# A gated recurrence moved between the units of the gates' projection, in a two-layer decoder trunk

## The edit

The input projections are put in another order, and the recurrence has no stage of its own. `forgetting_stage` projects the queries, the forget logits, the branch's gate and the values (three "fm" tiles and a "tm" tile), and works out `b`. `gates_stage` projects the gates (24 units) and computes the recurrence in between: TensorE runs level i behind unit 2i, the products between chunks behind unit 18, the outputs behind 19, the sums behind 20 and the spread behind 21; the other engines' steps stand in their own loops over the same units. The levels use one set of four psum banks in place of two. A further linear stage then projects the five other tiles (four "fm", one "tm"). `Linear` takes a kind for each tile. Buffers lie in other places, some on the other side of the memory. Steps not shown (`take`, `blend`, `inter`, `outputs`, `sums`, `spread`, `finish`, ...) do what `hgrn_stage` did in the same words.

```diff
+        w_hi, w_lo = self.shaped(self.hi[q % 2], t), self.shaped(self.lo[q % 2], t)
+        if self.kinds[t] == "fm":
+            if t and self.kinds[t - 1] == "fm":
                 pe.wait_ge(self.s["evac_done"], (t - 1) * 4 + q + 1)
+            elif t:
+                pe.wait_ge(self.s["evac_done"], (t - 1) * 4)
...
+def forgetting_stage(nc, m, l, gain, weights, act, psum, copy, z, k, following):
+
+
+
+
+    with ExitStack() as ctx, stage(nc, *LINEAR_SEMS, *Norm.SEMS, "first_unit", "dve_step", "f_ready", "log_done", "summed", weights=weights) as s:
         norm = Norm(nc, ctx, m, s, m.X, TB, [gain], [act], psum)
-        lin = Linear(nc, ctx, s, "fm", weights, act, TB, T, psum, norm)
+        lin = Linear(nc, ctx, s, ("fm", "fm", "fm", "tm"), weights, act, TB, T, psum, norm)
...
+                    if n == 12:
+                        a.wait_ge(s["f_ready"], 1)
+                        a.activation(f2(z), f2(z), ACT.Ln).then_inc(s["log_done"], 1)
...
+                    if n == 8:
...
+                    elif n >= 14:
+                        v.wait_ge(s["log_done"], 1)
+                        for h in (2 * n - 28, 2 * n - 27):
+                            for c in range(TB):
+                                x = z[:, h, c * P:(c + 1) * P]
+                                v.tensor_tensor_scan(x, m.ones[:], x, 0.0, ALU.mult, ALU.add).then_inc(s["summed"], 1)
...
-def hgrn_stage(nc, m, l, q, b, g, k, vtm, out, psum, io, sm):
...
+def gates_stage(nc, m, l, weights, h, sm, q, b, g, k, vtm, out, psum, io, following):
...
+    NL, NU = len(LEVELS), 24
+    level_at = {2 * i: i for i in range(NL + 1)}
+    INTER, OUT, SUMS, SPREAD = 18, 19, 20, 21
+    held_back = {*range(2, 2 * NL + 1, 2), 2 * NL + 1}
...
+                lin.sync(sp, following, rest_tile)
...
+                def level(i):
+                    if i:
+                        pe.wait_ge(s["mix_ready"], i)
+                    for x in range(H):
+                        if i:
+                            pe.wait_ge(s["level_taken"], H * (i - 1) + x + 1)
+                        for c in range(TB):
+                            cs = slice(c * P, (c + 1) * P)
+                            lhs, rhs = (k, q) if i == 0 else (mix[(i - 1) % 2], mix[(i - 1) % 2])
+                            mm = matmul(head(x)[:, cs], lhs[:, x, cs], rhs[:, x, cs], start=True, stop=True)
+                        mm.then_inc(s["mm_done"], 1)
...
+                for n in range(NU):
+                    lin.unit(pe, n // 4, n // 4 % 2, n < 8, n % 4)
+                    if n in level_at:
+                        level(level_at[n])
+                    elif n == INTER:
+                        inter()
+                    elif n == OUT:
+                        outputs()
+                    elif n == SUMS:
+                        sums()
+                    elif n == SPREAD:
+                        spread()
...
+                gone = 0
+                for n in range(NU):
+                    t, x = divmod(n, 4)
+                    lin.high(a, t, t % 2, t < 2, x)
+                    if n in level_at and n:
+                        grow(n // 2 - 1)
+                    elif n == 2 * NL + 1:
+                        grow_ends()
+                    elif n == INTER + 2:
+                        inter_out()
+                    elif n == OUT + 2:
+                        outputs_out()
+                    elif n == SUMS + 2:
+                        a.wait_ge(s["root_in"], 1)
+                        a.activation(root[0:HC, :], root[0:HC, :], ACT.Sqrt).then_inc(s["root_done"], 1)
+                    if n not in held_back:
+                        for done in range(gone, n):
+                            lin.block_out(a, done // 4, done // 4 % 2, done % 4, copy)
+                        gone = n
...
+                for n in range(NU):
+                    t, x = divmod(n, 4)
+                    lin.low(v, t, t % 2, t < 2, x)
+                    if n in level_at and n:
+                        if n == 2:
+                            v.wait_ge(s["masks_in"], 16)
+                        take(n // 2 - 1)
+                        blend(n // 2 - 1)
+                    elif n == 2 * NL + 2:
+                        take(NL)
+                        last_keys()
+                    elif n == 2 * NL + 3:
+                        last_queries()
+                    elif n == 2 * NL + 4:
+                        beyond()
+                    elif n == SUMS + 2:
+                        roots()
+                finish()
...
+        tm = early.enter_context(buffer(nc, "tm", [P, 2 * TB, W], F32, "right"))
+        with ExitStack() as ctx:
+            raw = two_tiles(nc, ctx, "right")
+            h = ctx.enter_context(hi_lo(nc, "hT", [P, KD, T], "right"))
+            w_first = Weights(m, raw, 0, 4, lambda t: tile_at(io["w_fm"], l * 7 + t) if t < 3 else tile_at(io["w_tm"], l * 2))
+            w_gate = Weights(m, raw, 1, 6, lambda t: tile_at(io["w_gate"], l * 6 + t))
+            w_second = Weights(m, raw, 0, 5, lambda t: tile_at(io["w_tm"], l * 2 + 1) if t == 3 else tile_at(io["w_fm"], l * 7 + (3, 4, 5, None, 6)[t]))
...
-            with hi_lo(nc, "hT", [P, KD, T]) as h, ExitStack() as ctx:
-                raw = two_tiles(nc, ctx)
-                w_fm = Weights(m, raw, 0, 7, lambda t: tile_at(io["w_fm"], l * 7 + t))
-                w_tm = Weights(m, raw, 1, 2, lambda t: tile_at(io["w_tm"], l * 2 + t))
-                normed_stage(nc, m, sm[:, 0:KD], w_fm, h, psum, fm_out, following=w_tm)
-                w_gate = Weights(m, raw, 0, 6, lambda t: tile_at(io["w_gate"], l * 6 + t))
-                linear_stage(nc, "tm", w_tm, h, 4, T, psum, copy_to(a, tm), following=w_gate)
-                gates_stage(nc, m, l, w_gate, h, sm, part(fm, 1), kk, m.rest_dram, psum)
-
-            hgrn_stage(nc, m, l, part(fm, 0), part(fm, 1), part(fm, 2), kk, part(tm, 0), part(fm, 0), psum, io, sm)
...
+            forgetting_stage(nc, m, l, sm[:, 0:KD], w_first, h, psum, first_out, four(first, 1), four(tm, 0), w_gate)
+            gates_stage(nc, m, l, w_gate, h, sm, four(first, 0), four(first, 1), four(first, 2), four(tm, 0), four(tm, 1), four(first, 0), psum, io, w_second)
+            second = later.enter_context(buffer(nc, "second", [P, 16, T], F32))
+
+            def second_out(t, b, bank):
+                return a.copy(tm[:, TB + b, :] if t == 3 else second[:, (0, 1, 2, None, 3)[t] * 4 + b, :], bank)
+
+            linear_stage(nc, ("fm", "fm", "fm", "tm", "fm"), w_second, h, TB, T, psum, second_out)
```

More of the change, by code:

```diff
@@ L75, with buffer @@
 _pool = []
-def buffer(nc, name, shape, dtype):
-    return nc.sbuf_tensor(f"{name}_{next(_serial)}", shape, dtype)
+def buffer(nc, name, shape, dtype, side=None):
+    return nc.sbuf_tensor(f"{name}_{next(_serial)}", shape, dtype, side=side)
 @contextmanager
@@ L202, in start, with two_tiles @@
             self.load(sp, p, p)
-def two_tiles(nc, ctx):
-    return [ctx.enter_context(buffer(nc, f"w{i}", [P, KD, W], F32)) for i in range(2)]
+def two_tiles(nc, ctx, side=None):
+    return [ctx.enter_context(buffer(nc, f"w{i}", [P, KD, W], F32, side)) for i in range(2)]
 class Linear:
     def __init__(self, nc, ctx, s, kind, weights, act, nb, N, psum, norm=None):
-        self.nc, self.s, self.kind, self.n, self.weights, self.norm = nc, s, kind, weights.n, weights, norm
+        self.nc, self.s, self.n, self.weights, self.norm = nc, s, weights.n, weights, norm
+        self.kinds = (kind,) * weights.n if isinstance(kind, str) else kind
         self.act, self.nb, self.N, self.ps = act, nb, N, psum
@@ L285, in unit @@
             for b in range(self.nb):
-                if q == 0 and not first:
+                if q == 0 and t >= 2 and self.kinds[t - 2] == "tm":
                     pe.wait_ge(self.s["evac_done"], (t - 2) * self.nb + b + 1)
@@ L320, in blocks_behind @@
             return
-        if self.kind == "fm" and q:
+        if t and (q == 0 if self.kinds[t - 1] == "fm" else q < self.nb):
+            self.block_out(eng, t - 1, 1 - p, q if self.kinds[t - 1] == "tm" else 3, copy)
+        if self.kinds[t] == "fm" and q:
             self.block_out(eng, t, p, q - 1, copy)
[L323 to L327, removed]
     def last_blocks(self, eng, copy):
         if copy is not None:
-            for b in range(3 if self.kind == "fm" else 0, self.nb):
+            for b in range(3 if self.kinds[-1] == "fm" else 0, self.nb):
                 self.block_out(eng, self.n - 1, (self.n - 1) % 2, b, copy)
@@ L517, in norm_stage @@
             block.tensor(norm.turns)
-def normed_stage(nc, m, gain, weights, act, psum, copy, following=None, ahead=None):
-    with ExitStack() as ctx, stage(nc, *LINEAR_SEMS, *Norm.SEMS, "first_unit", weights=weights) as s:
+def forgetting_stage(nc, m, l, gain, weights, act, psum, copy, z, k, following):
+    with ExitStack() as ctx, stage(nc, *LINEAR_SEMS, *Norm.SEMS, "first_unit", "dve_step", "f_ready", "log_done", "summed", weights=weights) as s:
```

(197 more changed lines are left out.)

221 lines of the change are left out of this document (30 added, 191 removed).

## What the kernel has to compute

```python
h = rmsnorm(x, norm_mix[l])
proj = h @ w_in[l]
hg_q, hg_f, hg_i, hg_g, s5_u, rt_q, rt_k, rt_v, rt_g, gate_logits = jnp.split(proj, split_at, axis=-1)
o_hg = hgrn2(hg_q, hg_f, hg_i, hg_g, lower_bounds[l], hgrn_norm[l])
o_s5 = s5(s5_u, ...)
o_rt = retention(rt_q, rt_k, rt_v, rt_g, positions)
gates = jax.nn.sigmoid(gate_logits + b_gate[l]).reshape(bsz, length, N_BRANCH, d)

def hgrn2(q, f_logit, inp, gate, lb, norm_g):
    f = lbf + (1.0 - lbf) * jax.nn.sigmoid(z)
    log_f = jnp.log(jnp.clip(f, HG_F_MIN, 1.0))
    k = (1.0 - lbf) * jax.nn.sigmoid(-z)
    b = jnp.cumsum(log_f)                      # within a chunk
    att[t, s] = sum_d q[t, d] * exp(b[t, d] - b[s, d]) * k[s, d]      # s <= t
    o = att @ v + what earlier chunks left     # then a norm of each head, times silu(gate)
```

## Baseline

| | us |
|---|---|
| median of three | 4890.12 (4889.72 to 4899.02) |
| the profiled execution, its own time | 4890.06 |
| its span | 4888.3 |
| TensorE busy | 4478.0 (92%) |
| VectorE busy | 2703.9 (55%) |
| ScalarE busy | 1695.1 (35%) |
| GpSimd busy | 712.8 (15%) |
| granted TensorE clock, mean | 0.961 |

### One profiled run, no edit

The page is one execution under the profiler, slowest core; times in us unless marked ns, Lnnn a source line. Parts: engine busy times, 40 slices in busy tenths (PEclk is TensorE's granted clock), DMA queues, the critical chain, the costliest instruction groups (busy, mean ns, idle before and its releaser), DMA issues. The chain is left out here.

```text
span 4888.3 us, 54415 instructions
## 1 busy us (share of the span) xinstructions
PE 4478.0 (92%) x21288; PEld 3646.2 (75%) x21288; DVE 2703.9 (55%) x4831; ACT 1695.1 (35%) x2131; POOL 712.8 (15%) x564
## 2 busy tenths in 40 slices
PE   5699878899999999988989996899999999999998
PEld 4577766767888888766777775676778888887776
DVE  6522444536755532799873226353677454258887
ACT  3323322333335542332323232323333455233333
POOL 0000210000000000554530003000000000035564
PEclk9899988999999999999999998999999999999999
DMA  4322113311445664887982222322234566479997
GB/s 177 149 104 104 56 72 121 112 61 61 147 142 186 201 202 155 324 298 280 344 315 110 80 112 84 92 73 86 91 109 142 166 204 202 159 279 341 344 346 267
DMA packets 349247, 842.86 MB, mean 172 GB/s; under 512 B 31296, under 2 KB 191808, under 8 KB 333632
## 3 DMA queue, kind: packets, MB, share of 16 engines
q1 hardware_dynamic: 303936, 705.00, 41.2%
q0 software_dynamic: 45056, 134.38, 7.3%
HBM read 683.56 MB, written 151.52 MB: 171 GB/s over the span
## 5 line engine op out<-in xcount | busy, mean ns | idle before, releaser
L2107 DVE TENSOR_TENSOR ul<-u,uh 128x1024 fp32r<-128x1024 f32 x256 | 313.4, 1224 | 735.6 <-ACT uh L2035 734.9
L1964 POOL DMA_INDIRECT pick_d<-gelu_of_dots,pick x256 | 280.0, 1094 | 2982.6 <-DMA gelu_of_dots<-ge 2572.4
L2009 PE MATMUL psum<-vh,ah 128*128 128x512 f32 x1536 | 487.3, 399 | 80.8 <-DVE al L2238 80.5
L307 DVE TENSOR_TENSOR w_lo<-w,w_hi 128x1024 fp32r<-128x1024 f32 x168 | 205.2, 1224 | 626.6 <-ACT w_hi L302 625.5
L1977 PE MATMUL psum<-h_lo,uh 128*128 128x512 f32 x2048 | 516.3, 394 | 12.2 <-DVE ul L2107 12.2
L1977 PE MATMUL psum<-h_hi,ul 128*128 128x512 f32 x2048 | 508.2, 390 | 0.0
L1977 PE MATMUL psum<-h_hi,uh 128*128 128x512 f32 x2048 | 505.8, 389 | 0.0
L2009 PE MATMUL psum<-vl,ah 128*128 128x512 f32 x1536 | 481.7, 395 | 0.0
L2009 PE MATMUL psum<-vh,al 128*128 128x512 f32 x1536 | 479.3, 394 | 0.0
L2066 ACT CAST vh<-v 128x1024 fp32r<-128x1024 f32 x256 | 268.6, 1049 | 536.6 <-PE psum L2009 463.3
L1977 PEld LDWEIGHTS psum<-h_lo,uh 128*128 128x128 f32 x2048 | 382.0, 189 | 90.7 <-DVE ul L2107 13.4
(11 more groups left out here) (439 smaller groups left out, 6642.8 us busy)
## 6 DMA issues: line engine op xcount, KB each, us to landing
u<-in_peer_u SPq DMA_DIRECT2D x256, 512.0 KB, 3.7
v<-in_peer_v SPq DMA_DIRECT2D x256, 512.0 KB, 6.2
gelu_of_dots<-ge SPq DMA_DIRECT2D x256, 256.0 KB, 2.2
gates_by_group<-held SPq DMA_DIRECT2D x24, 2048.0 KB, 9.8
act<-gelu_of_dots SPq DMA_DIRECT2D x64, 768.0 KB, 7.6
gate<-gates_by_group SPq DMA_DIRECT2D x64, 768.0 KB, 9.6
w<-in_w_fm SPq DMA_DIRECT2D x12, 2048.0 KB, 8.0
w<-in_w_gate SPq DMA_DIRECT2D x12, 2048.0 KB, 8.0
```

The lines of the kernel that those rows point to most:

```text
L307: v.tensor_tensor(self.shaped(self.lo[q % 2]), self.unit_of(p, q), self.shaped(self.hi[q % 2]).bitcast(F32), ALU.subtract).then_inc(self.s ...
L1964: pool.indirect_dma_start(pick_d[:, c:c + 1], None, every_dot, bass.IndirectOffsetOnAxis(ap=pick[:, 1, c:c + 1], axis=0)).then_inc(m.rows_ ...
L2009: mm = nc.tensor.matmul(sum_bank(b, half), q[p][:, b * P:(b + 1) * P], w[p][:, half * W:(half + 1) * W], start=(n == 0 and x == 0), stop=( ...
L2107: v.tensor_tensor(fw(ul[r]), u[r][:], fw(uh[r]).bitcast(F32), ALU.subtract).then_inc(s["u_lo"], 1)
```

## Measured

New time over old: 0.9877, so faster.

| | before | after |
|---|---|---|
| median, us | 4889.92 (4873.24 to 4899.02, four) | 4832.44 (4820.10 to 4840.80, four) |
| ratio of after to before | | 0.9877, 95% interval 0.9855 to 0.9898 |
| span of the profiled execution, us | 4888.3 | 4838.9 |
| TensorE busy, us | 4478.0 | 4470.8 |
| span less TensorE's busy time, us | 410.3 | 368.1 |

The kernel is 57.5 us faster, 1.2%, and the interval is clear of 1. Between the two profiled executions the span fell by 49.4 us, and 42.2 of these are time in which TensorE stood idle; its busy time is nearly the same.

The account below looks back on a forecast made before the run. It took TensorE to pace the gates' projection and a chain through GpSimd, ScalarE, VectorE and TensorE the recurrence. 89 + 5.5 - 55 = 40 us a layer, 80 in all, gives 4810 us, range 4790 to 4840.

Parts of the forecast that it names:

- the higher clock: In the gates' stage, TensorE's eight added levels were reckoned at this clock, 3.8 us each, 30 us a layer.
- The rest should hide: Other engines' recurrence work: each level wants about 7 us of VectorE, less of others; two units and a level give 15.
- TensorE's row grows by 55 us a layer: Gates' stage: levels 30 us, products between chunks, outputs, sums and spread perhaps 23, copies TensorE waits for 2.
- The clock sags in the levels: Risk in the gates' stage: the levels' short matmuls lower the granted clock, so a little less is gained.
- The strongest way to the other side: Each level pulls the clock down; all 24 gates' units losing 2.4 us costs 58 us a layer, giving 4926 us.
- the gaps between stages: Between the mixer's stages: one of four meetings, 5.5 us of idle TensorE, was to go; nothing was counted for the others.
- The sum of 40 us a layer: Per layer: 89 us of recurrence stage plus 5.5 of meeting removed, less 55 added to TensorE; 80 us in all.
- the 89 us: Length of the recurrence's own stage, 562.2 to 651.3 us, counted as removed in each layer.

## Review

### Why the prediction was right, and where 22 of its 80 us were lost

The forecast was 80 us less. The medians give 57.5 us less, inside the range. In what follows, "the stretch" is the part of a layer that was changed, from its first weight load to the retention's first load.

**The main cause.** The recurrence's steps pass from GpSimd to ScalarE to VectorE to TensorE and back, so in a stage of its own TensorE stood idle for 27 of its 89 us, at a granted clock of 0.82 over the stage. Between the units of the gates' projection, each level's matmuls find their operands ready. With the new order of projections kept and the recurrence put back into a stage of its own, the kernel took 4906.8 us, against 4832.4 us with the interleaving and 4888.6 us before; in the traces the interleaving is worth 35.9 and 35.8 us a layer. This is shown. The order of the projections is ruled out as the source: it alone made the kernel slower, by a ratio of 1.003 (1.0017 to 1.0044). The meeting that goes with the recurrence's stage is a small part of the 35.9 us: with the stage put back, the gaps are 3.1 us more.

A better clock is a part of the gain. TensorE was busy for 62.4 us in the recurrence's old stage, and the same matmuls add 53.4 us to the merged one. So of the 41 us between the 94.6 us removed (the stage and the gap ahead of it) and the 53.4 added, 32 are time in which TensorE had stood idle, and 9 are shorter busy time. Eight of these 9 lie in the levels, 38.0 us busy before and 29.8 after: the first level took 6.00 us behind a gap and 3.73 between two units, and the granted clock over the whole is 0.97 in place of 0.82. The prediction reckoned with "the higher clock" for the levels, but didn't say that it was part of the gain.

**"The rest should hide": right.** With VectorE's first product of every level done twice the time was 4838.5 us and the stretch no longer (425.4 and 422.2 us a layer, against 426.3 and 425.5). With each level's matmuls done twice it was 4884.5 us, 52 us more, and the merged stage grew by 26.5 us for 28.6 us of added matmuls. In the merged stage TensorE's own work is the whole price.

**"TensorE's row grows by 55 us a layer": right.** The 24 units of the gates took 137.4 us alone (419.3 to 556.7), and 190.8 us with the recurrence in between: 53.4 us. The eight levels took 28 us where the prediction had 30, and what follows them 22 where it had 23; no wait of note was left in either.

**"The clock sags in the levels" (as a risk): it did not.** The granted clock of the merged stage was 0.97. The strongest way to the other side, 2.4 us lost on every unit, did not happen: the unit behind a level took nearly as long as any other (2.12 us for its first eight matmuls, where 2.03 is usual). Behind the spread the clock did fall, once a layer: the granted clock was 0.56 from 484.7 to 491.0 us, and that unit took 2.6 us more than others (1.9 in the second layer). These are within the 53.4 us.

**The step that failed: the gaps between stages.** The prediction took 5.5 us off for one meeting and left the other three as they were. The four gaps of the kernel before came to 18.4 us, and the three that are left come to 17.3. The sum of 40 us a layer came out as 30 and 33 in the stretch. The first layer's books are these:

| | predicted, us | measured, us |
|---|---|---|
| recurrence's stage and the gap ahead of it, removed | 94.5 | 94.6 |
| TensorE's work added between the units | -55 | -53.4 |
| the other gaps: 3.6 and 5.1 before, 7.8, 8.2 and 1.3 after | 0 | -8.6 |
| the other 36 units, 215.2 us before and 218.3 after | 0 | -3.1 |
| sum | 39.5 | 29.5 (the traces' stretches: 29.6) |

Of the 8.6 us, 1.3 are a plain slip: the 89 us reached from the start of the recurrence's stage to the start of the retention, and so held one of the gaps that stay. The other 7.3 us lie in the two gaps ahead of the gates and behind them.

Behind the gates lie 4.6 us of it: the books have a gap of 3.6 us before and one of 8.2 us after. The prediction took off the meeting between the gates and the recurrence, 5.5 us. But that gap held the wait for the store of the gates' last tile, and this wait stayed. What went is a meeting between two projections without a store, 3.6 us. ScalarE's first work in the next stage came 4.7 us after its last copy in the kernel before and 5.2 us after it in the changed one, but 0.65 us after it where no store ends the stage. By these rows the wait was about 4 us in both kernels. What is new is that a projection comes next, which splits weights first (2.4 us), where the recurrence's first matmuls needed no preparation. Without the last store the gap of the changed kernel fell from 8.2 to 3.9 us. The rows are ScalarE's: in the kernel before, the meeting with the store and then a meeting without one; and in the changed kernel, the meeting with the store.

```profile
556.71 0.69 ACT L1313 ACTIVATE gates<-psum,small 128x512 f32<-128x512 f32 x1 [4.91 <-PE psum L281]
562.13 1.28 ACT L593 ACT_TABLE_LOAD   x1 [4.74 <-PEq L89]
...
365.18 0.58 ACT L2362 COPY fm<-psum 128x512 f32<-128x512 f32 x1 [4.99 <-PE psum L281]
366.42 1.99 ACT L302 CAST w_hi<-w 128x1024 fp32r<-128x1024 f32 x2 [0.65 <-PEq L89]
```

```profile
498.80 0.69 ACT L1206 ACTIVATE gates<-psum,small 128x512 f32<-128x512 f32 x1 [4.93 <-PE psum L284]
504.64 1.99 ACT L305 CAST w_hi<-w 128x1024 fp32r<-128x1024 f32 x2 [5.15 <-PEq L89]
```

Ahead of the gates lie 2.7 us, from 5.1 to 7.8 us. VectorE now clears `att` before the first low part (1.76 us); with that moved behind two units (in the same run as the store left out, but each acts on a gap of its own) the gap fell to 5.9 us. The rest is the low parts beside GpSimd's subtractions. The first two took 2.36 us in the kernel before, and 5.30 us here:

```profile
418.00 2.36 DVE L307 TENSOR_TENSOR w_lo<-w,w_hi 128x1024 fp32r<-128x1024 f32 x2 [12.33 <-ACT w_hi L302]
```

```profile
305.49 5.30 DVE L310 TENSOR_TENSOR w_lo<-w,w_hi 128x1024 fp32r<-128x1024 f32 x2
```

Further on in the merged stage, single rows show the same: a low part took 1.23 us where GpSimd was idle and 2.55 us beside it.

```profile
325.79 2.05 POOL L1344 TENSOR_TENSOR dlt<-first 128x1024 f32<-128x1024 f32 x1
326.36 2.55 DVE L310 TENSOR_TENSOR w_lo<-w,w_hi 128x1024 fp32r<-128x1024 f32 x1 [2.51 <-ACT w_hi L305]
...
332.55 1.23 DVE L310 TENSOR_TENSOR w_lo<-w,w_hi 128x1024 fp32r<-128x1024 f32 x1 [3.64 <-ACT w_hi L305]
```

GpSimd's instruction ends at 327.84, and VectorE's ends 1.07 us later, about its usual length. The Trainium skill, "SBUF — State Buffer", section "SBUF: two separate sides", says that a VectorE operation with two SBUF inputs and a GpSimd operation that reads SBUF take turns at a port pair, and that the later one blocks until the other is done. This pair of rows agrees to within 0.2 us. Inside the stage it cost nothing: TensorE was busy for 190.75 of 190.80 us.

Of the 3.1 us of slower projections, 0.5 is a wait of TensorE on a low part in the first projection, behind ScalarE's logarithm. The rest wasn't taken apart.

**The measured total.** The stretches give 62 us in two layers, the medians 57.5 us. With the recurrence's stage put back, the new order by itself made the kernel 18.2 us slower by the medians, and only 9.4 of these lie in the stretches. The prediction had nothing for the order, so this is where most of the missing 22 us went: about half of it in the stretch, and the other half outside, where the runs leave the cause open. The clock of the state-space branch's short matmuls moves one execution by 12 us a layer; what decides that clock was not tested either.

### What to carry to other kernels

Where a latency-bound chain and a matmul-bound stage stand side by side with no dependence between them, put the chain's steps between the matmul stage's units: the price is then the chain's own matmuls at the full clock, and what to check is that each of the other engines fits its steps into the time between two insertions (here 15 us, of which VectorE used about 9). Then write down every gap between stages before and after, with what ends it. Look at which meeting really goes: here the one with a wait for a store (about 4 us) stayed and a cheaper one went. And what the next stage must prepare before its first matmul (here 2.4 us of splitting weights) adds to the wait in front of it.

### What the runs showed of the hardware

The same 244 short matmuls of the state-space branch took 38.3 us at a granted clock of 1.00 and 50.5 us at 0.73, in different layers of one execution of the kernel before; its last 26.4 us ran at 0.60. With the recurrence put back, too, one layer had 1.00 and the other 0.62. A level of 32 matmuls of 128 columns in the midst of long ones did not lower the clock. The spread, 32 matmuls of 128 columns that use 16 rows, had a lower clock behind it in the first layer of all four kernels that interleave: the next eight matmuls of 512 columns took 3.19 to 3.78 us in place of 2.03.

A projection with the tokens on the partitions ran its matmuls of 512 columns 0.228 us apart in the kernel before (407.69, 408.14, 408.60 for two each) and 0.233 us apart after (298.23, 298.69, 299.16), at a granted clock of 1.00 in both stretches. That is about 1 us in eight units; the buffers lie elsewhere, but this wasn't tried.

ScalarE changed its table 16 times in the merged stage, for 20.5 us (1.28 us each), and none of it reached TensorE.
